# Turns moved behind the y groups, output waits per column, and banks by last use, in a hybrid RG-LRU and attention layer

## What was changed

The turn of a block leaves the side work, where it stood before the y groups of the next step, and is put behind the y groups of that step. An output group waits for each merged column and token half just ahead of the matmul that reads it, instead of once for the last column's second half. A dense group takes the bank of its pool that was used longest ago, counted over dense and score groups. The number of matmuls, transposes and transfers stays as it was.

```diff
--- before.py
+++ after.py
@@ -69,7 +69,9 @@
         self.last_group = {}
         self.nth = {}
         self.zpool = [0, 1, 2]
-        self.zc = self.sc = self.wc = self.mc = 0
+        self.used = [0] * 8
+        self.clock = 0
+        self.sc = self.wc = 0
         self.in_slot = [None] * RING
         for ps in range(2):
             self.one(ps)
@@ -77,16 +79,23 @@
     def add(self, *step):
         self.steps.append(step)
 
+    def use(self, b):
+        self.clock += 1
+        self.used[b] = self.clock
+
     def z(self, key, tile=None):
-        self.zc += 1
-        self.bank[key] = self.zpool[self.zc % len(self.zpool)]
+        b = min(self.zpool, key=lambda i: self.used[i])
+        self.use(b)
+        self.bank[key] = b
         if tile is not None:
             self.last_group[tile] = key
         self.add("z", key, tile)
 
     def s(self, key):
         self.sc += 1
-        self.bank[key] = 3 + self.sc % 3
+        b = 3 + self.sc % 3
+        self.use(b)
+        self.bank[key] = b
 
     def w(self, tile, wide=False):
         i = self.wc % RING
@@ -290,8 +299,6 @@
                     self.add("emb_consts", ps)
                     self.add("x_again", (ps, "e", 0))
                     self.add("x_again", (ps, "e", 1))
-                if 11 <= s <= 18:
-                    self.add("emb_turn", s - 11)
                 if 10 <= s <= 17:
                     self.add("emb", s - 10)
                     if s - 8 < 8:
@@ -299,6 +306,10 @@
             w0 = 20 if ps == 0 else 12
             if w0 <= s < w0 + 8:
                 self.add("wo", (ps, (s - w0) // 4, (s - w0) % 4))
+
+        def turn(step):
+            if ps == 0 and 13 <= step <= 20:
+                self.add("emb_turn", step - 13)
 
         self.zpool = [0, 1, 2]
         if ps == 0:
@@ -430,8 +441,10 @@
                         f()
             side(2 * c)
             y_tile(1, c)
+            turn(2 * c)
             side(2 * c + 1)
             y_tile(0, c)
+            turn(2 * c + 1)
 
         self.zpool = [0, 1, 2, 3, 4, 5, 6, 7]
         for cg in range(2, 4):
@@ -741,9 +754,9 @@
                 else:
                     tb, cg = key[2:]
                     wo = wo01[:, cg] if cg < 2 else wo23[ps][:, cg - 2]
-                    w.wait_ge(dve_y, (ps, "mx", 15, 1))
                     take(b)
                     for kc in range(16):
+                        w.wait_ge(dve_y, (ps, "mx", kc, tb // 4))
                         if kc % 4 == 0:
                             w.wait_ge(wo_in[kc // 4], (ps, cg, kc // 4))
                         mm = e.matmul(bank, lhsT=MX[:, kc, tb * 128:tb * 128 + 128], rhs=wo[:, kc, :], start=kc == 0, stop=kc == 15)
```

## The program it belongs to

```python
h = layer_norm(concat([meta, x]), ln_emb_g, ln_emb_b)
z = h @ w_in + b_in                                   # 2048 -> 12800
xr, gr, q, k, v, ga, mg = split(z)
hr  = rg_lru(causal_depthwise_conv(xr, conv_w, conv_b), ...)   # block gates, scan over tokens
y_a = (hr * silu(gr)) @ w_rnn_out                      # 2048 -> 2048
o   = sliding_window_sink_attention(rope(q), rope(k), v, sinks)
y_b = (o * silu(ga)) @ w_attn_out                      # 2048 -> 2048
g   = sigmoid(mg)
mixed = g[..., :2048] * y_a + g[..., 2048:] * y_b
out = layer_norm(2 ** 0.25 * h + mixed @ w_o + b_o, ln_g, ln_b)[:, 16:]
```

## The kernel as it stood

| | before |
|---|---|
| time, median of 3 runs | 2547.01 us (2405.7 to 2573.18) |
| profiled execution, its own time | 2406.97 us |
| span of the slowest core in it (core 6) | 2405.2 us |
| granted TensorE clock, mean of each core | 0.990 to 0.995 |
| TensorE matmuls busy | 2305.9 us (96%) |
| VectorE busy | 1314.1 us (55%) |
| ScalarE busy | 838.0 us (35%) |
| DMA, mean | 116 GB/s |
| chain that ended last, by engine | PE 86%, DVE 6%, issue 3%, DMA 2%, ACT 2% |

### Profiler output for the unedited kernel

One profiled execution on the slowest core, in us unless ns is written; L12 is line 12 of the kernel. 1 busy time (PEld: TensorE's weight loads), 2 busy tenths in 40 slices (PEclk: granted clock), 3 DMA queues, 4 the chain that ended last, 5 costly groups with the idle time before them and its releaser, 6 DMA issues.

```text
span 2405.2 us, 32769 instructions; the slowest of 8 cores (2394.8 to 2405.2 us)
## 1 busy us (share of the span) xinstructions
PE 2305.9 (96%) x11356; PEld 1073.8 (45%) x11560; DVE 1314.1 (55%) x1719; ACT 838.0 (35%) x1352; POOL 169.5 (7%) x317
## 2 busy tenths in 40 slices
PE   4899999999999999999999999989999999999998
PEld 3534444555544444444445444334444444444443
DVE  7545667688845365111684566568886451111167
ACT  4345566766620123110001656676664011100100
POOL 1000000000000000111000000000000000100100
PEclk9999999999999999999999999999999999999999
DMA  8334433344379977665875333334444886654573
GB/s 222 64 70 79 74 67 54 61 77 78 68 159 230 222 169 149 115 113 110 240 209 106 71 71 68 62 52 77 80 79 95 220 219 114 106 96 79 83 224 123
DMA packets 93520, 279.73 MB, mean 116 GB/s; under 512 B 29336, under 2 KB 40344, under 8 KB 80928
## 3 DMA queue, kind: packets, MB, share of 16 engines
q0 software_dynamic: 44928, 160.45, 39.6%
q1 hardware_dynamic: 48144, 116.65, 14.6%
q10 hardware_dynamic: 288, 0.52, 0.1%
HBM read 388.71 MB, written 37.75 MB: 177 GB/s over the span
## 4 chain that ended last, share of the span: by engine, by line
PE 86%; DVE 6%; issue 3%; DMA 2%; ACT 2%; SPq 1%; DVEq 0%; ACTq 0%; POOL 0%; POOLq 0%
PE ps L703 50%; PE ps L720 17%; PE ps L749 9%; PE ps L833 2%; PE ps L787 2%; DMA s_all<-x 2%; PE ps L814 1%; DVE s_all L1178 1%; PE ps L819 1%; PE ps L817 1%; SPq L1406 1%; PE ps L795 1%; PE ps L730 1%; DVE s_all L1208 1%; DVE s_all L1012 0%
## 5 line engine op out<-in xcount | busy, mean ns | idle before, releaser
L703 PE MATMUL ps<-s_all 128*128 128x512 bf16 (+2 forms) x6422 | 1387.0, 371 | 16.5 <-DVE s_all L1087 6.2
L703 PEld LDWEIGHTS ps<-s_all 128*128 128x128 bf16 x6560 | 634.4, 98 | 735.9 <-issue 53.3
L720 PE MATMUL ps<-s_all 128*128 128x512 bf16 x2004 | 448.1, 381 | 4.9 <-DVE s_all L1224 2.3
L1232 DVE SCALAR_TENSOR_TENSOR s_all<-s_all,ps 128x512 f32<-128x512 f32 x128 | 87.5, 686 | 539.9 <-PE ps L720 539.1
L981 ACT ACTIVATE s_all<-ps,s_all 128x512 f32<-128x512 f32 x128 | 87.8, 687 | 715.6 <-PE ps L703 709.5
L720 PEld LDWEIGHTS ps<-s_all 128*128 128x128 bf16 x2048 | 200.6, 98 | 245.2 <-issue 7.8
L893 ACT ACTIVATE s_all<-ps 128x512 bf16<-128x512 f32 x248 | 133.9, 592 | 286.4 <-PE ps L787 286.4
L749 PE MATMUL ps<-s_all 128*128 128x512 bf16 x1004 | 220.3, 379 | 4.9 <-DVE s_all L1240 3.8
L1328 POOL DMA_DIRECT2D s_all<-w_in x196 | 104.2, 532 | 1501.7 <-PE ps L703 1450.2
L749 PEld LDWEIGHTS ps<-s_all 128*128 128x128 bf16 x1024 | 100.0, 98 | 125.1 <-issue 4.7
L1116 DVE TENSOR_TENSOR s_all<-s_all 128x1024 bf16<-128x1024 bf16 x124 | 85.3, 688 | 101.5 <-ACT s_all L893 100.8
(11 more groups left out here) (101 smaller groups left out, 1786.3 us busy)
## 6 DMA issues: line engine op xcount, KB each, us to landing
s_all<-w_in POOLq DMA_DIRECT2D x196, 512.0 KB, 5.7
s_all<-x SPq DMA_DIRECT2D x32, 1024.0 KB, 9.0
s_all<-w_attn_out POOLq DMA_DIRECT2D x32, 512.0 KB, 6.1
s_all<-w_rnn_out POOLq DMA_DIRECT2D x32, 512.0 KB, 6.3
r_s<-s_all SPq DMA_DIRECT2D x16, 1024.0 KB, 5.4
s_all<-w_o POOLq DMA_DIRECT2D x32, 512.0 KB, 9.7
s_all<-r_s SPq DMA_DIRECT2D x16, 1024.0 KB, 6.5
out<-s_all SPq DMA_DIRECT2D x15, 1024.0 KB, 4.4
```

Of the source, the lines that this page charges most:

```text
L703: mm = e.matmul(bank[:, 0:n], lhsT=wt[:, kc, :], rhs=HT[ps][:, kc, cs:cs + n], start=kc == 0, stop=kc == 15)
L720: mm = e.matmul(bank, lhsT=wt[:, kc, :], rhs=src[:, kc, 512 * h:512 * h + 512], start=kc == 0, stop=kc == 15)
L1232: e.scalar_tensor_tensor(out=d, in0=d, scalar=1.0, in1=BK[plan.bank[key]], op0=ALU.add, op1=ALU.mult).then_inc(dve_y.sem, dve_y.step(key))
```

## Expected

The prediction took the kernel as bound by TensorE, with only its idle time to win: 6.8 + 3.8 + 2.3 - 1 = 11.9 us off 2405.7 us gives 2394 us, range 2384 to 2413 us.

## Measured

The kernel now needs 0.55% less time.

The changed kernel takes 2393.98 us (median, 2392.71 to 2395.47) against 2408.01 us. The ratio is 0.9945, with a 95% interval of 0.9933 to 0.9958: about 13.2 us less, 10 to 16 us by the interval.

What follows compares the result with a forecast made beforehand.

Steps and rivals of the forecast that it cites:

- I take off all 6.8 us: Turns in pass 1: TensorE's four waits for the store of hj end once turns stand behind the y groups; 6.8 us.
- I take off 3.8 us: Output groups: their two waits for the last merged column end with a wait per column and half; 3.8 us.
- I take off 2.3 us: First y group of each pass: its wait for a bank ends when it gets the one used longest ago; 2.3 us.
- add 1 us: First rnn group: the bank rule may hand it a bank the last heads still hold; costs 1 us.
- The way to the other side: Late y evictions on VectorE: eight steps each hold TensorE for a 2.35 us store, 18.8 us, ending at about 2412 us.

## Looking back

### Why the prediction was right

The forecast was 2394 us, 11.9 us less; measured were 2393.98 us and 13.2 us less (10 to 16 us). The total and the main cause were right, but not the size of its terms: the gain of the turns was set too low, and that of the output waits too high. That these errors cancelled, and the total came so near, is luck.

**The main cause** is TensorE's four waits for the embedded blocks. With the turns alone moved behind their step's y groups the kernel took 2397.63 us against 2408.1 us, about 9.2 us of the 13.2, and the merge stage of the first pass fell to 437.4 to 437.5 us on every core, from 444.9 to 448.3 us. The forecast said that VectorE is late with a block because its reciprocal waits for ScalarE's square root. It still does (22.8 us in seven waits from 850 to 1000 us, 42.8 us in eight before); what ended the waits is that TensorE comes for the block later.

**"I take off all 6.8 us" for the turns: right mechanism, too small.** The step priced a wait by its idle time alone. On the slowest core two of the four waits were followed by a y tile (the 32 matmuls of two y groups) of 8.76 us in place of 7.07, the first at a granted clock of 0.72 over 6 us. With the turns alone moved, cores without such a tile gained 7.4 us in the stage, the slowest of before 10.8 us. And the kernel's time is that of its slowest core: in the profile of before, the two cores with two slow tiles have the longest spans (2403.4 and 2405.2 us).

**"I take off 3.8 us" for the output waits: the step that failed.** The two waits did go, and with this part alone the merge stages fell by 2.3 and 2.2 us. But the last output weights are loaded only from the end of the last merge gate on and land 42 us later, where TensorE's work up to them is 40.6 us: with this part alone the first pass's output groups waited 2.2 us for that load on the slowest core, and the kernel took 2408.1 us, as before. The forecast did not ask what stood next behind the wait. In the whole change about half of the term is kept: the merge stages are 2.1 and 2.0 us shorter than with the turns alone (means), and on the slowest core the first pass's output groups wait 1.6 us for the load and their stage takes 112.1 us in place of 110.1.

**"I take off 2.3 us" for the banks, and add 1 us: right in kind.** The y groups no longer wait for a gate product. The cost foreseen, that the first dense group of the recurrence gets a bank that VectorE's last attention heads still hold, is there in the second pass: one wait of 5.9 us and a group of 4.99 us in place of 3.62 behind it, where gate and dense groups had waited 4.1 us before. The bank rule alone brought 1.7 us, with an interval that holds zero; the forecast net of 1.3 us lies in it. With the heads' banks counted as used, the wait became one of 4.1 us and the stage 2.5 us shorter, so the 1 us of cost was set too low.

**The way to the other side did not open.** The forecast feared eight stores of 2.35 us on TensorE's path, since VectorE now holds a block's store until the turn and evicts y groups only after it. VectorE does wait for turns (8.4 us from 850 to 1000 us). But in that stretch it still idles 37.3 us for y groups, and TensorE waits for nothing. That the six banks in turn give an eviction the time of the gate groups that follow is a reading of the plan, which no run tests.

**The sum.** The parts alone give 9.2, 0 and 1.7 us, 10.9 together, against 13.2; each has an interval of 2.4 to 3.3 us to either side, so the run times leave the difference open. The stage times point to the output waits, which are worth nothing alone and about 2 us in the whole change. The forecast's 11.9 us came out because the clock's share, left out, about made up for the output weights, left out too. And 2394 us was counted from the lowest time of before, 2405.7 us.

### What to carry to other kernels

Price a wait of TensorE by what runs behind it as well: compare the same tile behind a wait and without one, on each core, since the slowest core sets the time. Before taking a wait off, ask which transfer or buffer comes next and by how much it is early; where it is ready hardly sooner than the wait ends, little is gained. And count every user of a pool, when its members are handed out by last use: one that isn't counted looks free while it is held.

### What was not expected of the hardware

An idle time of only 1.94 us can be followed by a y tile of 8.76 instead of 7.07 us, and the same wait on another core, at another moment, by none: cores 1, 2 and 5 of before went through three waits of 1.94 to 1.95 us and one of 0.96 to 0.97, and each y tile behind them took 7.07 us. Behind the longer wait of 5.87 us, 16 matmuls took 4.99 us, at a granted clock of 0.71 over 5 us, where the group after it of the same size takes 3.62 us (core 1 of after):

```profile
1598.20 3.62 PE L716 MATMUL ps<-s_all 128*128 128x512 bf16 x16
```

The load of output weights holds up one core of each pair. In the three kernels whose output groups wait column by column, exactly one core of each pair (0 and 1, 2 and 3, 4 and 5, 6 and 7) waits for it in the first pass, 1.4 to 2.7 us, and in all twelve pairs it is the core that reached its first output group later, counted from its own first instruction. In the whole change these are cores 1, 2, 5 and 6, the four with the longest spans (2389.4 to 2391.2 us, against 2382.1 to 2385.6). Why one of each pair waits is not shown.
